# V matmuls in four pieces between the spreads, V gathers 15 tokens behind U, and a stretched front

## What was changed

`add_rows` is cut into four calls, each for 256 of the 1,024 columns of the same four tokens, one behind each of four spreads, where all 1,024 stood behind every fourth spread. Only the first waits for V, only the last sets V slots free. `LAG` goes from 8 to 15. The fronts of tiles 2 and 3 begin 12 and 16 tokens earlier on the scale, and their places behind the recurrence are stretched by 1.3; the pace of one tile's choice of experts goes from 0.87 to 0.94.

```diff
--- before.py
+++ after.py
@@ -139,8 +139,9 @@
              choose=75.1, fin=90.6)
 for _g in range(4):
     _F_AT[f"s{_g}"], _F_AT[f"se{_g}"] = 74.7 + 4.4 * _g, 75.0 + 4.4 * _g
-BEGINS = (-128.0, 3.0, 118.0, 240.0)
-CHOOSE_PACE = (0.55, 0.58, 0.78, 0.87, 1.5)
+BEGINS = (-128.0, 3.0, 106.0, 224.0)
+STRETCH = (1.0, 1.0, 1.3, 1.3)
+CHOOSE_PACE = (0.55, 0.58, 0.78, 0.94, 1.5)
 RECUR_SPAN = 31.0
 SLOTS = 3
 
@@ -732,12 +733,17 @@
     return BEGINS[n]
 
 
+def stretched(n, at):
+
+    return BEGINS[n] + min(at, 34.0) + max(at - 34.0, 0.0) * STRETCH[n]
+
+
 def slab_at(n, i, ct=0):
-    return begins(n) + _SLAB_AT[i] + CT * ct
+    return stretched(n, _SLAB_AT[i] + CT * ct)
 
 
 def front_at(n, name):
-    return begins(n) + _F_AT[name]
+    return stretched(n, _F_AT[name])
 
 
 def tokens(n):
@@ -1941,7 +1947,7 @@
 
 
 RU, RV, RH = 8, 8, 12
-LAG, LEAD = 8, 12
+LAG, LEAD = 15, 12
 GROUP = 16
 UB = 2
 ZW = 63
@@ -2293,18 +2299,21 @@
             mm = pe.matmul(ps[:, h, :], e["pick"][r, i, :], e["xp"][r, g % 2, :], start=True, stop=True)
         mm.then_inc(sem("e_xb"), 1)
 
-    def add_rows(k):
+    def add_rows(k, q):
+
         n, s = where(k)
-        pe.wait_ge(sem("e_hz"), k // BATCH + 1)
-        pe.wait_ge(v_in[k % RV // BATCH], 16 * BATCH * (k // RV + 1))
-        if s == 0 and 0 < n < NT:
-            pe.wait_ge(sem("e_ff"), n)
+        if q == 0:
+            pe.wait_ge(sem("e_hz"), k // BATCH + 1)
+            pe.wait_ge(v_in[k % RV // BATCH], 16 * BATCH * (k // RV + 1))
+            if s == 0 and 0 < n < NT:
+                pe.wait_ge(sem("e_ff"), n)
         r, b = s // BATCH, acc(n)
-        for h in range(2):
-            for c in range(BATCH):
-                mm = pe.matmul(ps[32 * c:32 * c + 32, b + h, :], e["hz"][:, (k + c) % RH, ZW // 2 - r:ZW // 2 - r + 32],
-                               e["V"][:, (k + c) % RV, h * 512:(h + 1) * 512], start=(r == 0), stop=(r == count(n) // BATCH - 1))
-        mm.then_inc(sem("e_mm"), BATCH)
+        for c in range(BATCH):
+            mm = pe.matmul(ps[32 * c:32 * c + 32, b + q // 2, q % 2 * 256:q % 2 * 256 + 256], e["hz"][:, (k + c) % RH, ZW // 2 - r:ZW // 2 - r + 32],
+                           e["V"][:, (k + c) % RV, q * 256:(q + 1) * 256], start=(r == 0 and q % 2 == 0),
+                           stop=(r == count(n) // BATCH - 1 and q % 2 == 1))
+        if q == 3:
+            mm.then_inc(sem("e_mm"), BATCH)
 
     yield -1.0
     pe.wait_ge(sem("e_zeroed"), 3)
@@ -2320,11 +2329,12 @@
         else:
             yield k - 0.4
         spread(k)
-        if k % BATCH == 0 and k >= LEAD:
-            add_rows(k - LEAD)
+        if k >= LEAD:
+            add_rows(k // BATCH * BATCH - LEAD, k % BATCH)
     for k in range(T - LEAD, T, BATCH):
-        yield k + LEAD + 0.5
-        add_rows(k)
+        for q in range(BATCH):
+            yield k + LEAD + 0.5 + 0.5 * q
+            add_rows(k, q)
 
 
 def running(m):
```

## The program it belongs to

```python
expert = i1[ci // 16] * N_KEYS + i2[ci % 16]     # 128 a token, with softmax gates

def apply(blk):
    x_b, e_b, g_b = blk
    hpre = jnp.einsum('tkd,td->tk', u_tab[e_b], x_b)
    return jnp.einsum('tk,tkd->td', g_b * jax.nn.gelu(hpre, approximate=False), v_tab[e_b])
...
x2 = layer_norm(DN_ALPHA * x1 + ff, ln2_g, ln2_b)
```

## The kernel as it stood

| | before |
|---|---|
| median of 3 runs | 2292.51 us (2292.45 to 2299.68) |
| profiled execution, its own time | 2284.84 us |
| span of the profile | 2282.9 us |
| PE busy | 1599.5 us (70%) |
| VectorE busy | 1378.0 us (60%) |
| GpSimd busy | 1009.1 us (44%) |
| HBM traffic over the span | 311 GB/s |

### Profiler output for the unedited kernel

How to read it: one execution, slowest core, us unless ns; L and a number is a source line. 1 busy time by engine, 2 the same in 40 slices (tenths; PEclk the granted TensorE clock), 3 DMA queues, 4 the chain that set the end, 5 groups by cost and what they waited for, 6 DMA issues and landing times. The chain is left out here.

```text
span 2282.9 us, 31986 instructions
## 1 busy us (share of the span) xinstructions
PE 1599.5 (70%) x12733; PEld 1018.4 (45%) x12757; DVE 1378.0 (60%) x2885; ACT 370.5 (16%) x681; POOL 1009.1 (44%) x1082
## 2 busy tenths in 40 slices
PE   7989978773388879359877835978785545555554
PEld 6878767672256556026655601656652001001000
DVE  0086953857655446876444578745357766676744
ACT  0122313111123101112320110233011001000000
POOL 0000002000465455556454556645455666677674
PEclk9989989887599989669998965989887566555556
DMA  5212084661789999989999999899999999999997
GB/s 154 68 55 65 19 224 112 211 189 56 293 339 396 398 401 401 385 318 374 385 399 401 401 388 377 339 366 388 398 388 392 375 359 399 406 385 401 389 392 282
DMA packets 269940, 711.54 MB, mean 312 GB/s; under 512 B 27011, under 2 KB 81758, under 8 KB 268762
## 3 DMA queue, kind: packets, MB, share of 16 engines
q0 software_dynamic: 151376, 553.01, 63.0%
q1 hardware_dynamic: 115768, 155.67, 19.9%
q10 hardware_dynamic: 2650, 0.85, 0.2%
HBM read 687.71 MB, written 21.82 MB: 311 GB/s over the span
## 5 line engine op out<-in xcount | busy, mean ns | idle before, releaser
L2240 DVE CUSTOM_DVE_ANT_0 arena<-arena,ps 128x1024 f32<-128x1024 f32 x520 | 634.5, 1220 | 530.5 <-PE ps L2293 296.9
L2178 POOL DMA_INDIRECT arena<-peer_v_dram,arena x520 | 492.6, 947 | 528.6 <-PE ps L2305 401.1
L2173 POOL DMA_INDIRECT arena<-peer_u_dram,arena x520 | 494.0, 950 | 288.4 <-issue 140.3
L2293 PE MATMUL ps<-arena 48*128 48x512 bf16 x1040 | 251.5, 477 | 435.6 <-DVE arena L2240 417.6
L1339 PE MATMUL ps<-arena 128*128 128x128 f32 (+1 forms) x3072 | 433.7, 300 | 103.2 <-DMA arena<-w_in_dram 35.0
L1339 PEld LDWEIGHTS ps<-arena 128*128 128x128 f32 x3072 | 397.9, 208 | 170.0 <-issue 115.7
L2305 PE MATMUL ps<-arena 128*32 128x512 f32 x2080 | 370.7, 849 | 6.0 <-DMA arena<-peer_v_dram,arena 6.0
L2293 PEld LDWEIGHTS ps<-arena 48*128 48x128 bf16 x1040 | 52.7, 96 | 657.0 <-DVE arena L2240 520.9
L392 PE MATMUL ps<-arena 128*128 128x260 f32 x960 | 211.2, 383 | 1.6 <-ACTq L476 1.6
L392 PEld LDWEIGHTS ps<-arena 128*128 128x128 f32 x960 | 182.2, 190 | 29.6 <-issue 1.7
L2274 ACT ACTIVATE arena<-arena 128x4 f32<-128x4 f32 x130 | 26.7, 205 | 921.9 <-DVE arena L2240 921.8
(11 more groups left out here) (337 smaller groups left out, 1751.4 us busy)
## 6 DMA issues: line engine op xcount, KB each, us to landing
arena<-w_in_dram SPq DMA_DIRECT2D x32, 1024.0 KB, 12.3
arena<-peer_wq_dram SPq DMA_DIRECT2D x32, 1024.0 KB, 14.6
arena<-w_out_dram SPq DMA_DIRECT2D x16, 1024.0 KB, 15.4
arena<-w_in_dram SPq DMA_DIRECT2D x30, 512.0 KB, 3.7
arena<-peer_u_dram,arena POOLq DMA_INDIRECT x520
arena<-peer_v_dram,arena POOLq DMA_INDIRECT x520
arena<-w_branch_a_dram SPq DMA_DIRECT2D x8, 1024.0 KB, 17.2
arena<-w_branch_b_dram SPq DMA_DIRECT2D x8, 1024.0 KB, 16.7
```

The costliest lines, as they stand in the source:

```text
L2173: pool.indirect_dma_start(e["U"][:, k % RU, :], None, a["peer_u"][0], offsets(k)).then_inc(u_in[k % RU // UB], 16)
L2178: pool.indirect_dma_start(e["V"][:, j % RV, :], None, a["peer_v"][0], offsets(j)).then_inc(v_in[j % RV // BATCH], 16)
L2240: dve.tensor_tensor_reduce(u, u, ps[:, 0:2, :], 1.0, 0.0, ALU.mult, ALU.add, e["hp"][:, c:c + 1]).then_inc(sem("e_h"), 1)
L2293: mm = pe.matmul(ps[:, h, :], e["pick"][r, i, :], e["xp"][r, g % 2, :], start=True, stop=True)
```

## Measured

The kernel now needs 18.1% more time.

The changed kernel takes 2,702 us (median; 2,693 to 2,719) against 2,290 us before: 1.181 times as long, 95% interval 1.178 to 1.184. It is 412 us slower. The profiled execution has a span of 2,706.5 us.

A forecast was written before the change was run, and what follows sets the result against it. Away from weight loads DMA rows were taken to bound the kernel, at 2.70 us a token; a new wait for V adds 109 us. 2,292 + 109 = about 2,400 us, range 2,310 to 2,470.

The forecast's parts named there:

- The loop of four tokens: Away from weight loads: piece, spread, product, three gathers and V's landing take 12.2 us for four tokens, 3.05 each, perhaps 3.3.
- Beside weight loads 4.0 us a token hides the loop mostly: Beside the fronts' weight loads: transfers at 400 GB/s already take 4.0 us a token, so the longer loop costs little.
- 310 tokens at 0.35 us: About 310 tokens outside the weight loads each lose 0.35 us to the new loop, 109 us more in all.
- That the pieces free GpSimd from its waiting for V slots: In the last 1,680 us: the change removes the 401.1 us in which GpSimd could not ask for V.
- That the block of V matmuls hid behind full transfers: The 3.61 us block every four tokens hid behind full transfers; DMA has only some per cent left to give.
- The stretch: The longer, stretched fronts beside the token loop cost or give little; no separate size was given.

## Looking back

### Why the direction was right and the size wrong

The kernel became 412 us slower, from 2,290 to 2,702 us. The main cause is the distance of 15 tokens between asking for U and asking for V. TensorE's V matmuls for a group of four tokens then need a V row that GpSimd asked for only one token earlier. TensorE issues in order, so it stands still until the row lands, with the next spread behind it; VectorE waits for the spread, and GpSimd may not ask for more U until VectorE has freed a U slot. TensorE waited 569.6 us for V in all, where it had waited 6.0. With the distance alone set to 12 the kernel took 2,393 us, which gives back 309 us; with the distance alone raised to 15 in the kernel before, 2,898 us.

What is left at 12 tokens, some 100 us, comes of four pieces behind four spreads, which set the V slots free three tokens later. With 12 tokens of distance and the four pieces together behind the first spread, the same instructions took 2,285 us, as long as the kernel before (ratio 0.9985, 0.996 to 1.001). This is a second limit behind the first, and no fixed share of the 412 us: at 15 tokens GpSimd did not stand at V slots, and there the pieces even saved 209 us (2,689 us with pieces and without the stretch, against 2,898 with the block).

**The loop of four tokens: right, and near in size.** The forecast was 12.2 us from one landing of V to the next, or 3.05 us a token, perhaps 3.3. Away from the fronts the trace shows 13.3 us: from asking for V to the piece that uses it took 6.3 us, in the mean of 47 rounds, where 5.5 was put in, and a piece 1.08 us where 0.9 was. The choosing of experts adds next to nothing there: rounds without it, near the end, take 13.1 to 13.4 us too. The Trainium skill, in "DMA: Bandwidth & Descriptors", section "Anatomy of one DMA — SWDGE (gpsimd) path", gives one transfer on this path about 2.0 us plus its bytes over 436 GB/s, which for 0.5 MB is an estimate of 3.2 us. No gather of this loop shows that time: with other gathers in the queue the shortest wait for V was 5.4 us from the ask, and it is that longer figure which sets the loop.

**"Beside weight loads 4.0 us a token hides the loop mostly": wrong, and the step that failed.** The forecast priced 310 tokens at 0.35 us, 109 us, and the 210 beside weight loads at nearly nothing. The 209 tokens beside the fronts lost 148 us, and 189 us in the kernel without the stretch, where the same work stands beside them as before. The forecast set the loop of 12.2 us against four times 4.0 us, a time per token that came from full transfers, and took the rest as slack. But the front's work stands in the same in-order streams as the spreads and products, so it lengthens the loop instead of filling its wait. Over the 52 rounds beside fronts the changed kernel needed 10.5 us in the mean from the use of one V row to the ask for the row that the next round waits for, against 7.1 us in the last 187 tokens, beside which no front matmuls are left; from that ask to the use it needed 7.4 against 6.3 us. That is 18.0 us a round of four tokens, against 14.9 for the same tokens in the kernel before.

The timeline of the changed kernel beside the front of tile 2 (L1345 is a front matmul, L2299 the spread, L2246 the product, L2184 the gather of V, L2312 a piece):

```profile
1299.90 0.61 PE L2299 MATMUL ps<-arena 48*128 48x512 bf16 x2
...
1301.45 2.66 PE L1345 MATMUL ps<-arena 128*128 128x128 f32 x16
...
1304.04 0.39 PE L2299 MATMUL ps<-arena 48*128 48x512 bf16 x2
1304.36 0.64 PE L2312 MATMUL ps<-arena 128*32 128x256 f32 x8
1304.47 1.22 DVE L2246 CUSTOM_DVE_ANT_0 arena<-arena,ps 128x1024 f32<-128x1024 f32 x1 [2.69 <-PE ps L2299]
...
1307.21 0.94 POOL L2184 DMA_INDIRECT arena<-peer_v_dram,arena  x1 [0.30 <-PE ps L2312]
...
1316.01 1.08 PE L2312 MATMUL ps<-arena 128*32 128x256 f32 x8 [6.73 <-DMA arena<-peer_v_dram,arena]
1317.01 2.08 PE L1345 MATMUL ps<-arena 128*128 128x128 f32 x8
1319.02 0.61 PE L2299 MATMUL ps<-arena 48*128 48x512 bf16 x2
```

Front matmuls of 2.66 us hold up the spread whose product lets GpSimd ask for V; TensorE starts on V 8.8 us after it is asked for at 1307.21, and, idle for 6.73 us, could do no front work in that time, since that stands behind the wait. From the first spread to the fifth are 19.1 us, 4.8 us a token. Traffic beside this front fell to 316 GB/s in the mean, but not in this wait, in which weights of the front were loaded beside the gathers (the columns are busy us of PE, weight loads, VectorE, ScalarE and GpSimd, then clock, DMA share and GB/s):

```profile
1307.00:1316.00 9.00, 2.28 (x18) 1.89 (x19) 2.32 (x6) 0.21 (x1) 4.68 (x5) 0.83 1.03 393
```

So beside a front the wait is in part again one for full transfers.

**310 tokens at 0.35 us: too small as well.** The last 187 tokens lost 112 us, 0.60 each, since the round is 13.3 us and not 12.2. The 115 tokens beside the recurrences and the end of the choosing lost 159 us, or 105 us without the stretch, 0.9 each; the reason was looked at in one place only, where VectorE's own work, part of the choosing, held back a product by 2.4 us.

**That the pieces free GpSimd from its waiting for V slots: wrong in sign.** The forecast listed the 401.1 us that GpSimd stood at V slots as removed by the change. At 15 tokens they are gone only because GpSimd stands at U slots instead (867.7 us waiting for the product). At 12 tokens, with the pieces apart, they were 513.2 us: the slots of a group come free behind its last piece.

**That the block of V matmuls hid behind full transfers: right.** With both waits repaired the pieces gave no measurable time (2,285 us, ratio 0.9985). The Trainium skill's "Perfetto Trace Analysis", section "Optimization Strategy", says that the same gap coming back on an engine that should be full can mean too little buffer space for the next tile. The trace has such a gap, 5 to 6 us in a round of 13.3 us, but the number of buffers was not its cause here: with the same eight V slots the waits were far smaller (100.0 us in all) once V was asked for earlier and its slots given back earlier.

**The stretch: near what was forecast.** It was put down as costing or giving little. Taking it out left 2,689 instead of 2,702 us at 15 tokens, and 2,370 instead of 2,393 us at 12, differences of 0.5% and 1% that these few runs do not settle.

### What to carry to other kernels

In a ring of slots between an engine that asks and one that uses, count both ends in steps of the loop: how many steps lie between the ask that the slowest condition allows and the use, and between the use and the moment the slot is given back. Compare the first with the time from asking to landing (here 6 us against one token of 2.7 us), and where an in-order engine would wait, add all that stands in its stream inside the loop, rather than set the wait against slack read from a stage that transfers bounded. Cutting a block into pieces moves the release of its buffers to the last piece, so the ask has to be moved with it; moved too far it loses more than the pieces can give (here 2,702 us at 15 tokens).

### What the runs showed of the hardware

Halving the width of the float32 V matmuls, from 512 to 256 columns, and doubling their number and their weight loads left the time of the group as it was: 3.54 us for the four pieces in a row against 3.61 us for the block. Over the last 187 tokens, beside which no front matmuls are left, the median was 3.64 us for both.

TensorE's granted clock, 0.59 in a stretch of those tokens before, stood at 0.50, the lower of its two levels (1.2 GHz), in a stretch of them after, where each round had 5 to 6 us without a matmul. The waits are not shown to be the reason, for with V 12 tokens behind U the clock was as low in a stretch where the tokens went nearly as fast as before (columns as above):

```profile
2100.00:2300.00 200.00, 120.70 (x748) 23.68 (x744) 135.51 (x322) 9.79 (x26) 141.73 (x149) 0.50 1.01 389
```

A piece took 1.08 us at the lower level and 0.64 us where the clock was higher. That is some 0.5 us in a round of 13.3, so the clock goes along with the loss and does not make it.

From asking for V to its use the changed kernel needed 6.3 us in the mean of the rounds of those tokens and 7.4 us beside fronts, where weight loads shared the transfers; the shortest of its waits was 5.4 us. GpSimd was held 0.94 us by a gather of 0.5 MB and began the next 0.30 us later.
